# Bias of the expert products: four TensorE products with a row of ones, or a row spread by GpSimd and added by VectorE

## The chip, the cores and the metric

One core of a Trainium2 chip runs the whole kernel. Its engines run at the same time and meet at semaphores: TensorE (PE: matrix products, results in the eight banks of PSUM), VectorE (DVE) and ScalarE (ACT) for element-wise work, GpSimd (POOL) and the queue engine SyncE (SP), which here only issues transfers (DMA). The metric is the device time of one launch, in microseconds, as the median of timed runs. A profiled execution was taken beside them; all rows below come from it.

## The reference, cut to what matters

One layer of a decoder for 520 tokens (512 of a prompt, 8 samples) of width 1024. After two mixers comes a mixture of experts, in which this change lies: each token goes to 4 of 32 experts, and each expert computes for its tokens

```python
hid = xb @ w_gu[e] + b_gu[e]                      # 1024 -> 2048: gate | up
gate = jnp.minimum(hid[..., :D_FF], SWIGLU_LIMIT)
up = jnp.clip(hid[..., D_FF:], -SWIGLU_LIMIT, SWIGLU_LIMIT)
act = (up + 1.0) * gate * jax.nn.sigmoid(SWIGLU_ALPHA * gate)
y = act @ w_dn[e] + b_dn[e]                       # 1024 -> 1024
```

The bias `b_gu` of the first product is what the change is about. All numbers are fp32.

## The kernel before

Three stages (input projection, mixers, routing) end at about 340 us; then comes the expert loop, one block of up to 128 tokens for each of the 32 experts, and then a tail (embedding gate, final norm).

Weights come in fp32 and are used as two parts of a shorter format, whose sum is the weight. A block's weights are 12 pieces of 1 MB (`w_slot`, 128x2048): pieces 0 to 7 are gate/up, 8 to 11 are down. For each piece ScalarE writes the high part (`hi`, line 1491, `pair_hi`), VectorE the rest (`lo`, line 1673, `pair_lo` = piece - high part), and TensorE multiplies tokens' high part and rest by the high part of the weight and tokens' high part by the rest: 12 products of 512 columns for a piece (`gate_up`, lines 1892 and 1895, into banks 0 to 3; `down`, lines 1913 and 1918, into banks 4 and 5). There are four `pair` buffers, so ScalarE and VectorE run at most four pieces ahead of TensorE (semaphore `half_used`). SP loads a piece into its slot as soon as both parts of the slot's last content are written.

The order on each engine is written out by hand. In block b TensorE does: four bias products (line 1884: a stationary tile of ones by the rows of `bias_sb`, which hold the bias's high part and rest), gate/up of b, the transposes of the tokens of b+1 (line 1863), down of b-1, the transposes of the activations of b (line 1874). So between the end of gate/up and the moment when the activations are wanted lie the down products of the block before. In that time ScalarE computes `gate(b)` from banks 0 and 1 (line 1512), VectorE clamps up from banks 2 and 3 (`clamp`, line 1694) and multiplies both (`activate`, line 1704).

GpSimd only issues transfers, in a `Fori` over blocks: `bias(b+1)` (line 1451), `fetch(b+2)` (the table of token numbers, line 1437, then a gather of the tokens' rows, line 1443), `store(b-1)` (another table, line 1456, then a scatter of the results, line 1461). After each of the table loads, the gather and the scatter it waits until the transfer has landed. `fetch(b+2)` also waits for the transposes of b+1, `store(b-1)` for the results.

The function whose parts are named below:

Of the kernel before, what the change touches and what calls it, by code (L numbers as in the profile page):

```python
# [20 lines left out]
F32 = mybir.dt.float32  # L21
# [61 lines left out]
def hybrid_layer(nc, x_prompt, x_sample, cache_k, cache_v, p_prompt, p_sample, g_mix, w_in, ln_v_g,  # L83
# [70 lines left out]
    bias_rows = dram("bias_rows", [2, 4, E, CB], F32)  # L154
# [52 lines left out]
    bias_h = at("bias_h", [E * NQ, 2 * D // NQ], F32R, MAIN + 2 * XT_B + TILES * 2 * CB * 4 + 2048)  # L207
    bias_l = at("bias_l", [E * NQ, 2 * D // NQ], F32R, MAIN + 2 * XT_B + TILES * 2 * CB * 4 + 4096)
# [8 lines left out]
    bias_low, bias_plus_one = sem("bias_low"), sem("bias_plus_one")  # L217
# [4 lines left out]
    z_done, z_read, v_var, v_std, va_ready, bias_cut = sem("z_done"), sem("z_read"), sem("v_var"), sem("v_std"), sem("va_ready"), sem("bias_cut")  # L222
# [57 lines left out]
    with nc.Block() as block:  # L280
        @block.sync
        def _(sp):
# [8 lines left out]
            sp.wait_ge(bias_cut, 1)  # L291
            sp.wait_ge(bias_low, 1)
            for part, rows in enumerate((bias_h, bias_l)):
                sp.dma_start(bias_rows[part].rearrange("q e n -> (q e) n"), rows[:].bitcast(F32)).then_inc(bias_stored, 16)
# [63 lines left out]
        def _(act):  # L358
# [27 lines left out]
            act.wait_ge(bias_plus_one, 1)  # L386
            nc.scalar.activation(bias_h[:], bias_f[:], ACT.Copy).then_inc(bias_cut, 1)
            for w in range(len(IN_COLS)):
                if 2 * w + LEAD < NZ:
                    hi(2 * w + LEAD)  # L390
                for t in range(TILES):
                    R, src = ROWS[t], bank[0:ROWS[t], zbank(w, t), :]
                    act.wait_ge(z_done, TILES * w + t + 1)
                    if w == 1 and t == 0:
                        act.wait_ge(bias_stored, 32)
# [21 lines left out]
        def _(dve):  # L417
# [489 lines left out]
    LATE = MAIN + 2 * XT_B + TILES * 2 * CB * 4 + 2 * D * 4 + 512  # L907
# [72 lines left out]
    with nc.Block() as block:  # L980
# [298 lines left out]
    bias_sb = scratch("bias_sb", [P, 2 * D], F32R)  # L1279
    ones_r = scratch("ones_r", [P, P], F32R)  # L1280
# [6 lines left out]
    xg_clear, ones_ready, xg_landed, bias_landed, idx_in_landed, idx_out_landed, y_stored = (sem(n) for n in (  # L1287
        "xg_clear", "ones_ready", "xg_landed", "bias_landed", "idx_in_landed", "idx_out_landed", "y_stored"))
    xg_turned, xg_hi_ready, xg_lo_ready = sem("xg_turned"), sem("xg_hi_ready"), sem("xg_lo_ready")
    acts_turned, aT_hi_ready, aT_lo_ready = sem("acts_turned"), sem("aT_hi_ready"), sem("aT_lo_ready")  # L1290
    gate_ready, up_read, acts_ready, y_ready = sem("gate_ready"), sem("up_read"), sem("acts_ready"), sem("y_ready")
# [80 lines left out]
    with nc.Block() as block:  # L1372
        @block.sync
        def _(sp):
# [22 lines left out]
            sp.wait_ge(half_used, piece(nb - 1, 0) + 1)  # L1397
            with nc.allow_non_contiguous_dma(reason="a column of gains for each chunk"):
                sp.dma_start(gain_pT[:], g_ple[0].rearrange("(c p) -> p c", p=P)).then_inc(gain_landed, 16)
            sp.dma_start(ple_in_s[:], p_sample[0, :, 0, :]).then_inc(ple_landed, 16)  # L1400
# [9 lines left out]
            down(nb - 1)  # L1410
            sp.dma_start(gain_f[:], g_final.rearrange("(o d) -> o d", o=1).to_broadcast([P, D])).then_inc(gain_landed, 16)
# [19 lines left out]
        def _(pool):  # L1431
# [33 lines left out]
            pool.wait_ge(ones_ready, 1)  # L1465
            bias(0)
            pool.wait_ge(xg_clear, 1)
            fetch(0)
            fetch(1)
            bias(1)  # L1470
            fetch(2)
            bias(2)
            fetch(3)
            store(0)
# [8 lines left out]
        def _(act):  # L1483
# [39 lines left out]
            def turn(b, down):  # L1523
# [5 lines left out]
                if down:  # L1529
                    for k in range(8, 11):  # L1530
                        hi(b, k)
                gate(b)
                if down:
                    hi(b, 11)
                x_hi(b + 1)
# [131 lines left out]
        def _(dve):  # L1667
# [22 lines left out]
            def clamp(b):  # L1690

                dve.wait_ge(half_used, piece(b, 7) + 1)
                for p in range(2):
                    mine(nc.vector.tensor_scalar(up_sb[:, p * CB:(p + 1) * CB], bank[:, 2 + p, :], 1.0 - LIMIT, 1.0 + LIMIT,
                                                 ALU.max, ALU.min), up_read)

            def activate(b):
                if not isinstance(b, int) or b >= 1:
                    dve.wait_ge(acts_turned, b)
                for p in range(2):  # L1700
                    dve.wait_ge(gate_ready, 2 * b + p + 1)
                    dve.wait_ge(up_read, 2 * b + p + 1)
# [4 lines left out]
            def turn(b, down):  # L1707
# [7 lines left out]
                clamp(b)  # L1715
                activate(b)
                if down:
                    lo(b, 11)
                x_lo(b + 1)
# [133 lines left out]
        def _(pe):  # L1853
# [227 lines left out]
```

## Time and profile before

| | us |
|---|---|
| median of 3 timed runs | 1594.67 (1593.73 to 1594.75) |
| the profiled execution | 1594.79 |
| its span, first to last instruction | 1593.2 |
| TensorE busy | 1503.7 (94% of the span) |
| VectorE busy | 1231.5 (77%) |
| ScalarE busy | 1021.2 (64%) |
| GpSimd busy | 185.9 (12%) |

The shares are means over stages with different limits. A busy time is that of instructions in work; issuing a transfer counts little, and waiting for it not at all. A row of the chain of waits tells what stood on the path that ended last; a row of the timeline gives start, duration, engine, line, operation and tiles, and in brackets the idle time of that engine just before, with what ended it.

### The profile page before, as it was taken

How to read it: one execution, taken by the hardware profiler on the slowest of the kernel's cores; microseconds unless marked ns; L12 is line 12 of the kernel's file. 1: busy time of each engine (PE TensorE's matmuls, PEld its weight loads, DVE VectorE, ACT ScalarE, POOL GpSimd, SP SyncE). 2: the span in 40 equal slices, each digit the busy share in tenths (PEclk: the TensorE clock that was granted, in tenths of full speed). 3: DMA queues.
4: the chain of work that ended last, by engine and by line, in shares of the span. 5: the costliest groups of instructions: out<-in, count | busy, mean ns of one | idle time of the engine just before them, and what ended most of it. 6: DMA issues, size and time to landing. Idle time of an engine off the chain costs nothing.

```text
span 1593.2 us, 20999 instructions
## 1 busy us (share of the span) xinstructions
PE 1503.7 (94%) x6907; PEld 1246.7 (78%) x6907; DVE 1231.5 (77%) x1024; ACT 1021.2 (64%) x964; POOL 185.9 (12%) x237
## 2 busy tenths in 40 slices
PE   4997979929999999999999999999999999999898
PEld 4886868817888888888888888888888888888676
DVE  5124451466989999888999998889999989889775
ACT  4224350326777777777777777777777777777645
POOL 7000000131101110111010111110101111100000
PEclk8997559759999999999999999999999999999999
DMA  9321120717999999999999999999999999998631
GB/s 306 122 83 30 40 87 23 280 63 271 393 368 384 365 365 365 372 376 375 371 368 381 360 364 382 373 367 372 374 371 369 367 373 381 368 368 302 249 128 41
DMA packets 109065, 465.90 MB, mean 292 GB/s; under 512 B 19058, under 2 KB 24698, under 8 KB 76266
## 3 DMA queue, kind: packets, MB, share of 16 engines
q1 hardware_dynamic: 93978, 445.24, 74.1%
q0 software_dynamic: 14432, 18.94, 3.4%
q10 hardware_dynamic: 624, 1.31, 0.3%
q8 instruction: 18, 0.29, 0.1%
q14 instruction: 13, 0.11, 0.0%
HBM read 457.50 MB, written 24.96 MB: 303 GB/s over the span
## 4 chain that ended last, share of the span: by engine, by line
PE 74%; DVE 2%; ACT 1%; DMA 1%; issue 0%; DVEq 0%; POOL 0%; SPq 0%; ACTq 0%; POOLq 0%
PE bank L1892 29%; PE bank L1895 14%; PE bank L1913 14%; PE bank L1918 7%; PE bank L78 4%; PE bank L1884 2%; PE bank L1874 2%; PE bank L1863 2%; DMA w_slot<-in_w_dn 1%; PE bank L1976 0%; DVE wg_lo L1819 0%; DVE h_in L1779 0%; ACT wg_hi L1636 0%; DMA xg<-hn_rows,idx_in 0%; ACT pair_hi L1491 0%
## 5 line engine op out<-in xcount | busy, mean ns | idle before, releaser
L1673 DVE TENSOR_TENSOR pair_lo<-w_slot,pair_hi 128x2048 fp32r<-128x2048 f32 x384 | 870.7, 2289 | 115.9 <-ACT pair_hi L1491 115.9
L1491 ACT ACTIVATE pair_hi<-w_slot 128x2048 fp32r<-128x2048 f32 x384 | 737.3, 1922 | 261.7 <-PE bank L1895 176.8
L1892 PE MATMUL bank<-pair_hi,xg_hi 128*128 128x512 f32 x1024 | 274.6, 390 | 0.8 <-issue 0.8
L1892 PE MATMUL bank<-pair_hi,xg_lo 128*128 128x512 f32 x1024 | 274.5, 390 | 0.0
L1895 PE MATMUL bank<-pair_lo,xg_hi 128*128 128x512 f32 x1024 | 273.9, 389 | 0.0
L1892 PEld LDWEIGHTS bank<-pair_hi,xg_hi 128*128 128x128 f32 x1024 | 192.8, 188 | 41.7 <-issue 1.5
L1892 PEld LDWEIGHTS bank<-pair_hi,xg_lo 128*128 128x128 f32 x1024 | 192.8, 188 | 40.1
L1895 PEld LDWEIGHTS bank<-pair_lo,xg_hi 128*128 128x128 f32 x1024 | 192.4, 188 | 40.0
L1913 PE MATMUL bank<-pair_hi,aT_hi 128*128 128x512 f32 x496 | 135.8, 395 | 0.0
L1918 PE MATMUL bank<-pair_lo,aT_hi 128*128 128x512 f32 x496 | 133.0, 390 | 0.0
L1913 PE MATMUL bank<-pair_hi,aT_lo 128*128 128x512 f32 x496 | 132.9, 390 | 0.0
L1918 PEld LDWEIGHTS bank<-pair_lo,aT_hi 128*128 128x128 f32 x496 | 93.1, 188 | 20.0
L1913 PEld LDWEIGHTS bank<-pair_hi,aT_lo 128*128 128x128 f32 x496 | 93.1, 188 | 19.9
L1913 PEld LDWEIGHTS bank<-pair_hi,aT_hi 128*128 128x128 f32 x496 | 90.8, 188 | 17.0
L78 PE MATMUL bank<-half_hi,xT_hi 128*128 128x512 f32 (+1 forms) x240 | 91.4, 381 | 5.9 <-DVE half_lo L254 5.9
L78 PE MATMUL bank<-half_hi,xT_lo 128*128 128x512 f32 (+1 forms) x240 | 91.0, 379 | 0.0
L78 PE MATMUL bank<-half_lo,xT_hi 128*128 128x512 f32 (+1 forms) x240 | 91.0, 379 | 0.0
L254 DVE TENSOR_TENSOR half_lo<-raw,half_hi 128x2048 fp32r<-128x2048 f32 (+1 forms) x12 | 25.4, 2135 | 72.2 <-ACT half_hi L247 72.2
L1443 POOL DMA_INDIRECT xg<-hn_rows,idx_in x33 | 36.8, 1115 | 308.0 <-PE bank L1863 288.2
L1461 POOL DMA_INDIRECT expert_rows<-y_sb,idx_out x32 | 41.0, 1281 | 197.9 <-DMA idx_out<-slot_table 122.3
L1863 PE MATMUL bank<-ident,xg 128*128 128x128 f32 x256 | 34.1, 277 | 28.9 <-DMA xg<-hn_rows,idx_in 28.9
L78 PEld LDWEIGHTS bank<-half_hi,xT_hi 128*128 128x128 f32 x240 | 45.8, 191 | 15.1 <-issue 6.0
(298 smaller groups left out, 1494.1 us busy)
## 6 DMA issues: line engine op xcount, KB each, us to landing
w_slot<-in_w_gu SPq DMA_DIRECT2D x256, 1024.0 KB, 6.9
w_slot<-in_w_dn SPq DMA_DIRECT2D x128, 1024.0 KB, 7.3
raw<-in_w_in SPq DMA_DIRECT2D x3, 2048.0 KB, 23.2
y_in<-expert_rows SPq DMA_DIRECT2D x3, 2048.0 KB, 10.1
raw<-in_w_o SPq DMA_DIRECT2D x2, 2048.0 KB, 8.2
raw<-in_w_ple_gate SPq DMA_DIRECT2D x2, 2048.0 KB, 10.7
uq<-in_x_prompt SPq DMA_DIRECT2D x4, 512.0 KB, 6.9
h_rows<-uq SPq DMA_DIRECT2D x4, 512.0 KB
```

Of the source, the lines that this page charges most:

```text
L78: last = nc.tensor.matmul(out, a(cx), b[:, cw, 0:cols], start=start and i == 0 and j == 0, stop=stop and i == len(chunks) - 1 and j == 2)
L1443: pool.indirect_dma_start(xg[:], None, hn_rows, bass.IndirectOffsetOnAxis(idx_in[:, 0:1], 0), bounds_check=last_token, oob_is_err=False).t ...
L1461: pool.indirect_dma_start(expert_rows, bass.IndirectOffsetOnAxis(idx_out[:, 1:2], 0), y_sb[:], None, bounds_check=last_row, oob_is_err=Fal ...
L1491: nc.scalar.activation(pair_hi[pair(b, k)][:], w_slot[k + down][:], ACT.Copy).then_inc(hi_ready, 1)
L1673: mine(nc.vector.tensor_tensor(pair_lo[pair(b, k)][:], w_slot[k + down][:], pair_hi[pair(b, k)][:].bitcast(F32), ALU.subtract), lo_ready)
L1863: last = nc.tensor.transpose(bank[:, 6 + c // 4, (c % 4) * P:(c % 4 + 1) * P], xg[:, c * P:(c + 1) * P], ident[:])
L1874: last = nc.tensor.transpose(bank[:, 6 + p, c * P:(c + 1) * P], acts[:, p * CB + c * P:p * CB + (c + 1) * P], ident[:])
L1884: nc.tensor.matmul(bank[:, n, :], ones_r[:], bias_sb[:, n * CB:(n + 1) * CB], start=True, stop=False)
L1892: nc.tensor.matmul(bank[:, n, :], x[:, c, :], w_hi[:, n * CB:(n + 1) * CB], start=False, stop=False)
L1895: last = nc.tensor.matmul(bank[:, n, :], xg_hi[:, c, :], w_lo[:, n * CB:(n + 1) * CB], start=False, stop=c == KC - 1)
L1913: nc.tensor.matmul(bank[:, first_bank + s, :], a[:, 2 * j + i, :], w_hi[:, i * D + s * CB:i * D + (s + 1) * CB], start=j == 0 and i == 0 a ...
L1918: last = nc.tensor.matmul(bank[:, first_bank + s, :], aT[0][:, 2 * j + i, :], w_lo[:, i * D + s * CB:i * D + (s + 1) * CB], start=False, s ...
```

## The change

The bias products on TensorE go, and with them the tile of ones, the split of the bias into two parts in the first stage, and `bias`. In their place:

- GpSimd loads the bias of a block as four rows of 512 (`bias_quarters`), spreads each to all 128 partitions (`spread`, four `partition_broadcast`) once VectorE has read the block before, and clamps the up half in SBUF (`clamp`, two `tensor_scalar`).
- VectorE adds the spread bias as it reads banks 2 and 3 (`add_up`), then banks 0 and 1 (`add_gate`); TensorE's next gate/up waits for these reads.
- ScalarE applies its function in place to what VectorE wrote.
- In VectorE's and ScalarE's programs the split of the next block's tokens (`x_lo`, `x_hi`) and that of piece 11 change places with the gate and the product.
- SP issues two small loads of the tail later, behind the last block's down weights.

```diff
@@ GpSimd
-            def bias(b):
+            def bias_quarters(b):
                 e = expert_of(pool, b)
+                for q in range(NQ):
+                    pool.dma_start(bias_row[32 * q:32 * q + 1, :], bias_rows[q, e:e + 1, :] if isinstance(e, int)
+                                   else bias_rows[q, bass.ds(e, 1), :]).then_inc(bias_landed, 16)
+            def spread(b):
                 if not isinstance(b, int) or b >= 1:
-                    pool.wait_ge(half_used, piece(b - 1, 0) + 1)
-                pool.dma_start(bias_sb[0:2, :].rearrange("s (q n) -> s q n", q=NQ).bitcast(F32),
-                               bias_rows[:, :, e, :]).then_inc(bias_landed, 16)
+                    pool.wait_ge(gate_added, 2 * b)
+                    pool.wait_ge(up_added, 2 * b)
+                pool.wait_ge(bias_landed, 16 * NQ * (b + 1))
+                pool.sem_inc(indices_seen, 1)
+                for q in range(NQ):
+                    last = nc.gpsimd.partition_broadcast(bias_sb[:, q * CB:(q + 1) * CB], bias_row[32 * q:32 * q + 1, :], P)
+                last.then_inc(bias_spread, 1)
+                pool.wait_ge(bias_spread, b + 1)
+            def clamp(b):
+                for p in range(2):
+                    pool.wait_ge(up_added, 2 * b + p + 1)
+                    pool.sem_inc(indices_seen, 1)
+                    part = up_sb[:, p * CB:(p + 1) * CB]
+                    nc.gpsimd.tensor_scalar(part, part, 1.0 - LIMIT, 1.0 + LIMIT, ALU.max, ALU.min).then_inc(up_clamped, 1)
+                pool.wait_ge(up_clamped, 2 * (b + 1))
...
             with pool.Fori(2, nb - 1) as b:
-                bias(b + 1)
+                bias_quarters(b + 1)
+                clamp(b)
                 fetch(b + 2)
+                spread(b + 1)
                 store(b - 1)
+            clamp(nb - 1)
@@ ScalarE
-                act.wait_ge(half_used, piece(b, 7) + 1)
-                if not isinstance(b, int) or b >= 1:
-                    act.wait_ge(acts_ready, 2 * b)
                 for p in range(2):
-                    nc.scalar.activation(gate_sb[:, p * CB:(p + 1) * CB], bank[:, p, :], ACT.Gelu_apprx_sigmoid).then_inc(gate_ready, 1)
+                    act.wait_ge(gate_added, 2 * b + p + 1)
+                    part = gate_sb[:, p * CB:(p + 1) * CB]
+                    nc.scalar.activation(part, part, ACT.Gelu_apprx_sigmoid).then_inc(gate_ready, 1)
@@ VectorE
-            def clamp(b):
+            def add_up(b):
                 dve.wait_ge(half_used, piece(b, 7) + 1)
+                dve.wait_ge(bias_spread, b + 1)
                 for p in range(2):
-                    mine(nc.vector.tensor_scalar(up_sb[:, p * CB:(p + 1) * CB], bank[:, 2 + p, :], 1.0 - LIMIT, 1.0 + LIMIT,
-                                                 ALU.max, ALU.min), up_read)
+                    mine(nc.vector.tensor_tensor(up_sb[:, p * CB:(p + 1) * CB], bank[:, 2 + p, :],
+                                                 bias_sb[:, D + p * CB:D + (p + 1) * CB], ALU.add), up_added)
+            def add_gate(b):
+                for p in range(2):
+                    mine(nc.vector.tensor_tensor(gate_sb[:, p * CB:(p + 1) * CB], bank[:, p, :], bias_sb[:, p * CB:(p + 1) * CB],
+                                                 ALU.add), gate_added)
@@ TensorE
-                    pe.wait_ge(gate_ready, 2 * b)
-                    pe.wait_ge(up_read, 2 * b)
-                pe.wait_ge(bias_landed, 16 * (b + 1))
-                for n in range(4):
-                    nc.tensor.matmul(bank[:, n, :], ones_r[:], bias_sb[:, n * CB:(n + 1) * CB], start=True, stop=False)
+                    pe.wait_ge(gate_added, 2 * b)
+                    pe.wait_ge(up_added, 2 * b)
```

How the instructions of one turn of the loop stand on GpSimd, in the kernel before (from the wait of the bias row on; rows ISA without tiles and REGISTER_ALU handle registers):

```order
L1451 ISA [waits half_used]
L1451 DMA bias_sb<-bias_rows 2x4x512
L1437 DMA idx_in<-slot_table 128x2
L1443 DMA xg<-hn_rows,idx_in 128x1024 [waits idx_in_landed,xg_turned]
L1456 ISA [waits xg_landed]
L1456 DMA idx_out<-slot_table 128x2
L1461 DMA expert_rows<-y_sb,idx_out 2080x1024 [waits idx_out_landed,y_ready]
L1475 ISA [waits y_stored]
```

[...]

```order
L1445 DMA bias_row<-bias_rows 1x16x32
...
L1467 ISA [waits up_added]
L1467 TENSOR_SCALAR up_sb<-up_sb 128x512
L1467 TENSOR_SCALAR up_sb<-up_sb 128x512 [waits up_added]
L1431 ISA [waits up_clamped]
L1431 DMA idx_in<-slot_table 128x2
L1437 DMA xg<-hn_rows,idx_in 128x1024 [waits idx_in_landed,xg_turned]
L1456 ISA [waits bias_landed]
L1456 ISA bias_sb<-bias_row 128x512 x4
L1473 ISA [waits bias_spread]
L1473 DMA idx_out<-slot_table 128x2
L1478 DMA expert_rows<-y_sb,idx_out 2080x1024 [waits idx_out_landed,y_ready]
```

The load of the token table (`idx_in`) stood right behind that of the bias row; it now stands behind the clamp, which waits for VectorE's addition and with it for the end of gate/up. The broadcasts stand between the gather and the store.

VectorE around the end of gate/up, before (`pair_lo_2` and `pair_lo_3` are pieces 10 and 11, `pair_lo_0` with `w_slot_0` is the first piece of the next block):

```order
L1673 TENSOR_TENSOR pair_lo_2_108<-w_slot_10_100,pair_hi_2_104 128x2048 [waits hi_ready]
L1694 TENSOR_SCALAR up_sb_2732<-bank 128x512 [waits half_used]
L1704 SCALAR_TENSOR_TENSOR acts_2733<-gate_sb_2731,up_sb_2732 128x512 [waits up_read,gate_ready]
L1673 TENSOR_TENSOR pair_lo_3_109<-w_slot_11_101,pair_hi_3_105 128x2048 [waits hi_ready]
L1679 TENSOR_TENSOR xg_lo_2730<-bank,xg_hi_2729 128x512 [waits xg_hi_ready]
L1673 TENSOR_TENSOR pair_lo_0_106<-w_slot_0_90,pair_hi_0_102 128x2048 [waits hi_ready]
```

And in the changed kernel:

```order
L1696 TENSOR_TENSOR pair_lo_2_106<-w_slot_10_98,pair_hi_2_102 128x2048 [waits hi_ready]
L1717 TENSOR_TENSOR up_sb_2724<-bank,bias_sb_2729 128x512 [waits bias_spread]
L1722 TENSOR_TENSOR gate_sb_2723<-bank,bias_sb_2729 128x512 x2
L1702 TENSOR_TENSOR xg_lo_2722<-bank,xg_hi_2721 128x512 [waits xg_hi_ready]
L1696 TENSOR_TENSOR pair_lo_3_107<-w_slot_11_99,pair_hi_3_103 128x2048 [waits hi_ready]
L1732 SCALAR_TENSOR_TENSOR acts_2725<-gate_sb_2723,up_sb_2724 128x512 [waits up_clamped,gate_ready]
L1696 TENSOR_TENSOR pair_lo_0_104<-w_slot_0_88,pair_hi_0_100 128x2048 [waits hi_ready]
```

Two additions stand where one clamp stood; the product (`acts`) comes last and waits for GpSimd's clamp (`up_clamped`), with the next block's pieces queued behind it.

## Rows read from the trace of the kernel before

**Rows 1.** Stage of the loop: stretch, its length, busy (instructions) by engine, clock, DMA, GB/s.
```profile
422.60:1435.50 1012.90, 1012.90 (x4698) 843.12 (x4697) 911.12 (x571) 767.28 (x574) 118.80 (x143) 1.00 0.98 371
```

**Rows 2.** Chain of waits, one block: start, us, what.
```profile
834.30 1.85 PE bank L1913 x8
...
846.10 0.92 PE bank L1884 x4
847.02 1.81 PE bank L1892 x8
...
868.79 0.87 PE bank L1863 x8
869.67 0.46 PE bank L1913 x2
```

**Rows 3.** VectorE's groups in that block: count, then busy us, mean ns, idle before.
```profile
L1673 DVE TENSOR_TENSOR pair_lo<-w_slot,pair_hi 128x2048 fp32r<-128x2048 f32 x13 | 29.5, 2289 | 3.9 <-ACT pair_hi L1491 3.9
L1679 DVE TENSOR_TENSOR xg_lo<-bank,xg_hi 128x512 fp32r<-128x512 f32 x2 | 1.3, 682 | 0.0
```

**Rows 4.** GpSimd's timeline, one block.
```profile
835.12 1.06 POOL L1443 DMA_INDIRECT xg<-hn_rows,idx_in  x1 [9.11 <-PE bank L1863]
843.29 0.57 POOL L1456 DMA_DIRECT2D idx_out<-slot_table  x1 [7.12 <-DMA xg<-hn_rows,idx_in]
849.54 1.03 POOL L1461 DMA_INDIRECT expert_rows<-y_sb,idx_out  x1 [5.68 <-DMA idx_out<-slot_table]
860.30 0.62 POOL L1451 DMA_DIRECT2D bias_sb<-bias_rows  x1 [9.72 <-issue]
860.95 0.57 POOL L1437 DMA_DIRECT2D idx_in<-slot_table  x1
870.49 1.06 POOL L1443 DMA_INDIRECT xg<-hn_rows,idx_in  x1 [8.97 <-PE bank L1863]
```

**Rows 5.** GpSimd's transfers, whole span: count, KB each, median us from issue to landing.
```profile
idx_in<-slot_table POOLq DMA_DIRECT2D x33, 1.0 KB, 5.9
...
expert_rows<-y_sb,idx_out POOLq DMA_INDIRECT x32, 8.7
```

**Rows 6.** GpSimd's timeline at the loop's start and end.
```profile
346.94 1.41 POOL L1443 DMA_INDIRECT xg<-hn_rows,idx_in  x1 [2.34 <-DMA idx_in<-slot_table]
351.83 0.56 POOL L1437 DMA_DIRECT2D idx_in<-slot_table  x1 [3.49 <-DMA xg<-hn_rows,idx_in]
358.77 1.04 POOL L1443 DMA_INDIRECT xg<-hn_rows,idx_in  x1 [6.38 <-DMA idx_in<-slot_table]
...
1455.40 0.58 POOL L1456 DMA_DIRECT2D idx_out<-slot_table  x1 [3.67 <-DMA expert_rows<-y_sb,idx_out]
...
1499.17 1.02 POOL L1461 DMA_INDIRECT expert_rows<-y_sb,idx_out  x1 [2.26 <-DMA idx_out<-slot_table]
```

**Rows 7.** GpSimd's arithmetic in the first stage, with VectorE's split beside it.
```profile
19.12 1.09 POOL L331 TENSOR_SCALAR_AFFINE_SELECT wsp<-wsp 128x1024 f32<-128x1024 f32 x1 [7.54 <-DMA sink_b<-in_sinks]
20.59 0.40 POOL L337 CAST dist_f<-dist_i 128x256 f32<-128x256 int32 x1
L341 POOL TENSOR_SCALAR alibi<-dist_f x8: 839/862/2908, 21.1 to 29.4; 128x256 f32<-128x256 f32 x8
24.52 2.29 DVE L254 TENSOR_TENSOR half_lo<-raw,half_hi 128x2048 fp32r<-128x2048 f32 x1 [1.92 <-ACT half_hi L247]
```

**Rows 8.** GpSimd's timeline: the first AFFINE_SELECT.
```profile
1.41 0.29 POOL L313 TENSOR_SCALAR_AFFINE_SELECT ident<-ident 128x128 f32<-128x128 f32 x1 [0.24 <-POOL ident L311]
```

**Rows 9.** Chain of waits at the start of the loop.
```profile
341.15 1.76 DVE bias_sb L1726
...
353.62 1.71 PE bank L1884 x4
```

**Rows 10.** SyncE's and ScalarE's timeline at the end of the loop.
```profile
1476.83 0.46 SPq L1411 DMA_DIRECT2D gain_f<-in_g_final  x1
...
1488.17 5.00 ACT L1636 ACTIVATE wg_hi<-raw,gain_pT 128x512 fp32r<-128x512 f32 x8
```

More of the change, by code:

```diff
@@ L289, in _ @@
                 col += cols
[L291 to L294, printed above, removed]
+            sp.wait_ge(bias_plus_one, 1)
+            sp.dma_start(bias_rows.rearrange("q e n -> (q e) n"), bias_f[:]).then_inc(bias_stored, 16)
             for w in range(2):
@@ L1278, in hybrid_layer @@
     y_sb = scratch("y_sb", [P, D])
[L1279 to L1280 removed]
+    bias_sb = scratch("bias_sb", [P, 2 * D])
+    bias_row = scratch("bias_row", [P, CB])
     idx_in = scratch("idx_in", [P, 2], I32)
@@ L1286, in hybrid_layer @@
     hi_ready, lo_ready, half_used = sem("hi_ready"), sem("lo_ready"), sem("half_used")
-    xg_clear, ones_ready, xg_landed, bias_landed, idx_in_landed, idx_out_landed, y_stored = (sem(n) for n in (
-        "xg_clear", "ones_ready", "xg_landed", "bias_landed", "idx_in_landed", "idx_out_landed", "y_stored"))
+    xg_clear, bias_spread, xg_landed, bias_landed, idx_in_landed, idx_out_landed, y_stored = (sem(n) for n in (
+        "xg_clear", "bias_spread", "xg_landed", "bias_landed", "idx_in_landed", "idx_out_landed", "y_stored"))
     xg_turned, xg_hi_ready, xg_lo_ready = sem("xg_turned"), sem("xg_hi_ready"), sem("xg_lo_ready")
     acts_turned, aT_hi_ready, aT_lo_ready = sem("acts_turned"), sem("aT_hi_ready"), sem("aT_lo_ready")
-    gate_ready, up_read, acts_ready, y_ready = sem("gate_ready"), sem("up_read"), sem("acts_ready"), sem("y_ready")
+    gate_added, up_added, gate_ready, acts_ready, y_ready = (sem(n) for n in (
+        "gate_added", "up_added", "gate_ready", "acts_ready", "y_ready"))
+    up_clamped = sem("up_clamped")
     def piece(b, k):
@@ L1394, in _ @@
                 down(b - 1)
[L1397 to L1400, printed above, removed]
             for w in range(2):
@@ L1410, in _ @@
             down(nb - 1)
+            sp.wait_ge(gate_added, 2 * nb)
+            sp.wait_ge(up_added, 2 * nb)
+            with nc.allow_non_contiguous_dma(reason="a column of gains for each chunk"):
+                sp.dma_start(gain_pT[:], g_ple[0].rearrange("(c p) -> p c", p=P)).then_inc(gain_landed, 16)
+            sp.dma_start(ple_in_s[:], p_sample[0, :, 0, :]).then_inc(ple_landed, 16)
             sp.dma_start(gain_f[:], g_final.rearrange("(o d) -> o d", o=1).to_broadcast([P, D])).then_inc(gain_landed, 16)
@@ L1463, in store @@
                 pool.wait_ge(y_stored, 16 * (b + 1))
-            pool.wait_ge(ones_ready, 1)
-            bias(0)
+            bias_quarters(0)
             pool.wait_ge(xg_clear, 1)
             fetch(0)
+            spread(0)
+            bias_quarters(1)
             fetch(1)
-            bias(1)
+            clamp(0)
             fetch(2)
-            bias(2)
+            spread(1)
+            bias_quarters(2)
+            clamp(1)
             fetch(3)
+            spread(2)
             store(0)
             with pool.Fori(2, nb - 1) as b:
-                bias(b + 1)
+                bias_quarters(b + 1)
+                clamp(b)
                 fetch(b + 2)
+                spread(b + 1)
                 store(b - 1)
+            clamp(nb - 1)
             store(nb - 2)
@@ L1531, in turn @@
                         hi(b, k)
+                x_hi(b + 1)
                 gate(b)
@@ L1714, in turn @@
                         lo(b, k)
-                clamp(b)
-                activate(b)
+                add_up(b)
+                add_gate(b)
+                x_lo(b + 1)
                 if down:
                     lo(b, 11)
-                x_lo(b + 1)
+                activate(b)
             def ahead(b):
@@ L1725, in _ @@
             mine(nc.vector.memset(xg[:], 0.0), xg_clear)
-            mine(nc.vector.memset(bias_sb[:].bitcast(F32), 0.0))
-            mine(nc.vector.memset(ones_r[:].bitcast(F32), 1.0), ones_ready)
             ahead(0)
@@ L1741, in _ @@
                 lo(last, k)
-            clamp(last)
+            add_up(last)
+            add_gate(last)
+            lo(last, 11)
             activate(last)
-            lo(last, 11)
             lo(nb, 0, 8)
@@ L1891, in gate_up @@
                         for n in range(4):
-                            nc.tensor.matmul(bank[:, n, :], x[:, c, :], w_hi[:, n * CB:(n + 1) * CB], start=False, stop=False)
+                            nc.tensor.matmul(bank[:, n, :], x[:, c, :], w_hi[:, n * CB:(n + 1) * CB], start=c == 0 and x is xg_hi, stop=False)
                     pe.wait_ge(lo_ready, piece(b, c) + 1)
```

27 lines of the change are left out of this document (10 added, 17 removed).

## The prediction

> **What bounds the kernel now.** I read the stretch of the expert loop first, then the chain of waits inside one block, then what each engine waits for there. From 422.6 to 1435.5 us TensorE is busy in all of the 1012.90 us, at full granted clock [rows 1]. The chain of one block is TensorE alone, from the first down product to the first one of the next block: 869.67 - 834.30 = 35.37 us, of which the four bias products are 0.92 us [rows 2]. So a product that goes shortens the block, as long as nothing else needs over 35.37 - 0.92 = 34.45 us. Three others are near it. The DMA engines show a share of 0.98 [rows 1]. VectorE runs 12 splits of 2289 ns and four pairs of 512 columns at 0.68 us each [rows 3], some 32.9 us. The third is easily overlooked, since GpSimd's instructions are busy about 4 us of a block: its waits. It issues a DMA, waits until it has landed, and goes on, so its program is one serial chain. In one block [rows 4]: gather issued at 835.12, its rows there and the next issue at 843.29 (8.17 us), index table there and scatter issued at 849.54 (6.25), scatter landed and next instruction at 860.30 (10.76), bias row 0.65, then the next index table, issued at 860.95. Only there it has slack: an index table of a block lands 5.9 us after its issue [rows 5], at 866.9, and the gather waits for TensorE's transposes until 870.49. GpSimd's own chain is therefore about 35.4 - 2.8 = 32.6 us; it lies under TensorE's by less than 3 us.
>
> **The change part by part.**
>
> TensorE loses 4 products in each of 32 blocks: 32 x 0.92 = 29.4 us, and a bit more in the first two (1.71 us in block 0) [rows 2, 9].
>
> GpSimd's chain is lengthened, and a piece that was under cover comes out. Per turn of the loop:
> - Transfers that stay: gather 8.17, table and wait 6.25, scatter with the turn of the loop 10.76 = 25.2 us [rows 4].
> - The index table of the gather now stands behind the clamp, and the clamp behind VectorE's addition, which needs the end of the gate/up products. So its landing no longer runs while GpSimd waits for TensorE: 6.9 us with weights streaming (an issue of 0.56 and 6.38 of idle), 3.0 us in a quiet moment (0.6 and 2.34) [rows 6]. If GpSimd is late, the weight loads pause just then, because VectorE stands and frees no slot; I take 3.0.
> - Four bias issues in place of one: 4 x 0.62 = 2.5 us [rows 4].
> - Two clamps of 128x512. A one-input TENSOR_SCALAR of 256 columns takes 862 ns [rows 7]; doubled, 1.72 each, 3.4 us. Below, at the rate of the AFFINE_SELECT (1.09 us for 1024 columns), 1.1 us together; above, two of the slowest row (2908 ns), 5.8.
> - Four broadcasts of 128x512, which no row shows. As cheap as a CAST (0.40 us for 256 columns, so 0.8), they are 3.2 us. But GpSimd and VectorE get in each other's way: the fifth TENSOR_SCALAR, started with the split at 24.52 us, took 2908 instead of 862 ns, until that split was over [rows 7]. In the loop the broadcasts fall among back-to-back splits of the same kind; if every one waits so (2.05 us), they are 11.4 us. I take the middle, 7.3. Below: 4 x 0.55 = 2.2.
> [...]
>
> Sum: 25.2 + 3.0 + 2.5 + 3.4 + 7.3 + 11.8 = 53.2 us, against the 34.45 us that TensorE would need. The chain closes on itself: clamp, table, gather, broadcast, table, scatter, bias rows, next clamp. GpSimd becomes the bound by some 18 us, and TensorE waits for it in this way: the late clamp holds VectorE at the product gate x up; behind it in VectorE's queue stand the four splits of the next block's first weights, and TensorE's transposes of the activations wait for that product. After the clamp it takes 0.7 us for VectorE's product, 0.9 for TensorE's eight transposes and 868.79 - 847.02 = 21.8 for gate/up, 23.4 us in all, to the next end of gate/up [rows 2, 3], and GpSimd is back only 50 us later; it never waits for TensorE, and a fall of TensorE's clock in the pauses would cost nothing.
>
> [...]
> The row of TENSOR_SCALAR gives 3.4 us for the clamps [rows 7]. [...]
>
> VectorE gets one more pair of 0.68 us (two additions for one clamp): 32.9 + 1.4 = 34.3 us. That would be close to a bound at 34.45, and costs nothing at 53. ScalarE's gate now reads what VectorE wrote; that is hidden in the same pause.
>
> Start: the memset of the bias, 1.76 us, stands on the chain ahead of GpSimd's first issue [rows 9] and goes, with that of the ones; GpSimd issues its four bias rows while it would idle. About -3 us, and -2 for block 0's products. Then the first spread and clamp stand between the fetches: up to +8 us. The last turn has no bias issues: -2.5. I book the start and end as 0, within -8 and +10. The two small loads that SP now issues behind the last down weights stand where the final gain is issued, at 1476.83; one is needed at 1488.17 [rows 10], which covers it; the other feeds transposes ahead of the last down products, so a quiet landing of 3.0 us may show: 0 to 3 us. The split of the bias that goes in the first stage stands on no row of the chain: 0 to -2.5 us.
>
> **Sum.** 30 intervals between clamps grow from 35.37 to 53.2: +535 us. The profiled execution took 1594.79 us (span 1593.2, 1.6 around it), 0.1 over the median of the three timed runs: 1594.8 + 535 = 2130 us.
>
> **The rivals.**
> [...]
> *GpSimd keeps up, and TensorE stays the bound.* The gain of 29.4 us and the start give 1594.8 - 32 = 1562 us; if the DMA engines, at 0.98 of 35.37 = 34.7 us, or VectorE's 34.3 with its waits stop it first, 1575. It decides itself at a chain of 34.45 us. [...] Against it: at that pace weights stream as they do now, and then the transfers take what [rows 4] shows.
> [...]
>
> **How the numbers follow.** Forecast (both reloads dear, GpSimd the bound, chain of 46 to 61 us, 1910 to 2360): 0.62. Cheap reloads: 0.22. Dearer: 0.09. GpSimd keeps up: 0.07. The range reaches into the cheap case as far as 1730 and into the dear one as far as 2420. This kernel's time can be told from no change at 0.2%, 3 us. Only the third case is faster, and part of it ends within 0.2%, held back by the DMA engines: faster 0.05, same 0.02, slower 0.93.
>
> **What would show it.** Right: in the loop VectorE's product waits for GpSimd's clamp in every block, for 15 us or more; GpSimd waits for the additions hardly ever; TensorE's block is 46 to 61 us, its busy share about 0.65; idle of several us before the first broadcast and the first clamp with no transfer that explains it; no bias products; the DMA share near 0.65. Wrong: idle of a microsecond at those two places (cheap reloads), broadcasts of under 1 us each (no interference), GpSimd waiting for the additions again (then TensorE is still the bound, and the block is 34.5 us).

## The result, and the profile after

The changed kernel takes 2291.58 us (median of 4 runs, 2288.59 to 2294.82) against 1594.54 us of the kernel before on the same chip: a ratio of 1.437, 95% interval 1.435 to 1.440. It is 697 us slower; the forecast was 535 us slower, with a range up to 2420 us.

The page of the changed kernel, busy time and then the chain by engine:

```profile
PE 1571.3 (69%) x6779; PEld 1271.2 (56%) x6779; DVE 1279.5 (56%) x1085; ACT 1024.3 (45%) x963; POOL 622.7 (27%) x525
...
DMA 31%; issue 31%; POOL 15%; PE 5%; POOLq 2%; DVE 1%; ACT 1%; DVEq 0%; ACTq 0%
```

The 128 bias products are gone (TensorE had 6907 instructions before), and TensorE, which was the bound, is now 5% of the chain. Transfers and "issue" make 62% of it: the chain runs through GpSimd, mostly while GpSimd executes nothing. That answers to [rows 1] and [rows 2], where TensorE was busy throughout. The stage of the loop, one turn of GpSimd in it, and two short stretches of that turn (columns as in [rows 1]):

```profile
428.00:2182.00 1754.00, 1138.25 (x4828) 916.98 (x4829) 1016.12 (x669) 814.68 (x611) 540.56 (x420) 0.80 0.58 224
1007.66:1065.22 57.56, 37.31 (x160) 30.18 (x160) 34.15 (x22) 26.95 (x20) 18.84 (x14) 0.83 0.59 225
1023.98:1032.20 8.22, 8.22 (x38) 6.82 (x37) 8.22 (x5) 5.83 (x4) 0.00 (x0) 1.00 1.00 378
1058.17:1065.22 7.05, 0.00 (x0) 0.00 (x0) 0.00 (x0) 0.00 (x0) 0.00 (x0) 0.50 0.00 1
```

A block takes 57.56 us instead of 35.37. In the last stretch next to nothing happens: no engine is busy, 1 GB/s moves, and the granted clock is 0.50, where the stretch above it has 1.00. This is GpSimd's timeline of that turn, which answers to [rows 4]:

```profile
1007.66 3.96 POOL L1467 TENSOR_SCALAR up_sb<-up_sb 128x512 f32<-128x512 f32 x2 [6.76 <-issue]
1012.40 0.74 POOL L1431 DMA_DIRECT2D idx_in<-slot_table  x1 [0.78 <-POOL up_sb L1467]
1015.38 2.43 POOL L1437 DMA_INDIRECT xg<-hn_rows,idx_in  x1 [2.24 <-DMA idx_in<-slot_table]
1032.20 7.89 POOL L1456 PARTITION_BROADCAST bias_sb<-bias_row  x4 [14.40 <-issue]
1040.87 0.74 POOL L1473 DMA_DIRECT2D idx_out<-slot_table  x1 [0.77 <-POOL bias_sb L1456]
1047.28 1.11 POOL L1478 DMA_INDIRECT expert_rows<-y_sb,idx_out  x1 [5.68 <-DMA idx_out<-slot_table]
1055.82 2.21 POOL L1445 DMA_DIRECT2D bias_row<-bias_rows  x4 [7.43 <-issue]
1065.22 3.96 POOL L1467 TENSOR_SCALAR up_sb<-up_sb 128x512 f32<-128x512 f32 x2 [7.20 <-issue]
```

Three idle times of the turn end with "issue", not with a transfer: 14.40, 7.43 and 7.20 us. Most of the 7.43 is the scatter on its way (6.95 us in the chain). The chain of the same turn parts the other two:

```profile
1015.38 8.07 DMA xg<-hn_rows,idx_in
...
1023.98 8.22 issue
1032.20 7.90 POOL bias_sb L1456 x4
...
1058.17 7.06 issue
1065.22 1.96 POOL up_sb L1467
```

The gather's rows are there at 1023.45, the bias rows long before, and yet the first broadcast starts at 1032.20, 8.22 us after the last step of GpSimd's sequencer; the clamps start 7.06 us after the last such step. The last instructions ahead of those two gaps stand in the sequencer, each of 7 to 37 ns:

```profile
L1456 POOLq MODIFY_POOL_CONFIG  x64: 7/11/16, 348.1 to 2129.6; - x64
L1467 POOLq MODIFY_POOL_CONFIG  x64: 11/37/37, 377.9 to 2159.5; - x64
```

They stand at the places where the order of the changed kernel has its rows `L1456 ISA` and `L1467 ISA` without tiles, two at a time (64 each for 32 blocks). Such a pair with the idle time behind it is called an exchange below; the texts on record call it a reload or an exchange of libraries. The trace shows the instructions and the idle time; what is exchanged it does not show.

The gap ahead of the broadcasts is one of the shorter ones in this turn. In the chain of the whole loop the gaps ahead of the clamps are 6.6 to 7.8 us (7.0 on average) and those ahead of the broadcasts 7.9 to 11.1 us (9.2 on average); the longest, with the broadcasts behind it:

```profile
967.15 11.12 issue
978.27 4.47 POOL bias_sb L1456 x4
```

Who waits because of it (all waits, us in total, times, longest):

```profile
DVE acts L1732 <- POOL up_sb L1467: 634.4, 64, 22.8
PEld bank L1902 <- DVE acts L1732: 613.3, 60, 23.2
PE bank L1902 <- DVE acts L1732: 603.4, 62, 22.7
POOL bias_sb L1456 <- issue: 510.7, 32, 18.9
```

VectorE's product waits 19.8 us per block for the clamp (634.4 us over 32 blocks), TensorE's transposes for the product: the wait that the prediction named.

### The profile page after: what moved, and what is told of

It reads as the page before. It is cut to its first block, busy times and chain, and to the rows that moved or that the text cites. A ratio compares the mean times of both kernels' runs of the same rounds, so it can differ in the third digit from the quotient of the medians.

```text
span 2287.0 us, 21701 instructions
## 1 busy us (share of the span) xinstructions
PE 1571.3 (69%) x6779; PEld 1271.2 (56%) x6779; DVE 1279.5 (56%) x1085; ACT 1024.3 (45%) x963; POOL 622.7 (27%) x525
## 4 chain that ended last, share of the span: by engine, by line
DMA 31%; issue 31%; POOL 15%; PE 5%; POOLq 2%; DVE 1%; ACT 1%; DVEq 0%; ACTq 0%
DMA xg<-hn_rows,idx_in 12%; DMA expert_rows<-y_sb,idx_out 10%; POOL bias_sb L1456 9%; DMA idx_out<-slot_table 7%; POOL up_sb L1467 5%; DMA idx_in<-slot_table 3%; PE bank L78 2%; PE bank L1917 1%; POOLq L1302 1%; POOL bias_row L1445 0%; PE bank L1920 0%; PE bank L1938 0%; PE bank L2000 0%; POOLq L1445 0%; DVE wg_lo L1847 0%
## 5 line engine op out<-in xcount | busy, mean ns | idle before, releaser
L1902 PE MATMUL bank<-ident,acts 128*128 128x128 f32 x248 | 69.1, 434 | 603.4 <-DVE acts L1732 603.4
L1732 DVE SCALAR_TENSOR_TENSOR acts<-gate_sb,up_sb 128x512 f32<-128x512 f32 x64 | 58.3, 911 | 634.4 <-POOL up_sb L1467 634.4
L1902 PEld LDWEIGHTS bank<-ident,acts 128*128 128x128 f32 x248 | 44.3, 217 | 628.9 <-DVE acts L1732 613.3
L1456 POOL PARTITION_BROADCAST bias_sb<-bias_row x128 | 209.0, 1733 | 510.7 <-issue 510.7
L1917 PE MATMUL bank<-pair_hi,xg_hi 128*128 128x512 f32 x1024 | 305.0, 423 | 2.5 <-issue 2.5
L1917 PE MATMUL bank<-pair_hi,xg_lo 128*128 128x512 f32 x1024 | 295.7, 414 | 0.0
L1528 ACT ACTIVATE aT_hi<-bank 128x512 fp32r<-128x512 f32 x62 | 33.7, 594 | 466.2 <-PE bank L1902 466.2
L1467 POOL TENSOR_SCALAR up_sb<-up_sb 128x512 f32<-128x512 f32 x64 | 124.2, 1940 | 242.2 <-issue 239.7
L1445 POOL DMA_DIRECT2D bias_row<-bias_rows x128 | 66.0, 516 | 229.4 <-issue 223.8
L1437 POOL DMA_INDIRECT xg<-hn_rows,idx_in x33 | 76.5, 2319 | 81.8 <-DMA idx_in<-slot_table 76.2
```

The source lines that it names most:

```text
L1437: pool.indirect_dma_start(xg[:], None, hn_rows, bass.IndirectOffsetOnAxis(idx_in[:, 0:1], 0), bounds_check=last_token, oob_is_err=False).t ...
L1445: pool.dma_start(bias_row[32 * q:32 * q + 1, :], bias_rows[q, e:e + 1, :] if isinstance(e, int) else bias_rows[q, bass.ds(e, 1), :]).then_ ...
L1456: last = nc.gpsimd.partition_broadcast(bias_sb[:, q * CB:(q + 1) * CB], bias_row[32 * q:32 * q + 1, :], P)
L1467: nc.gpsimd.tensor_scalar(part, part, 1.0 - LIMIT, 1.0 + LIMIT, ALU.max, ALU.min).then_inc(up_clamped, 1)
L1732: mine(nc.vector.scalar_tensor_tensor(acts[:, cols], gate_sb[:, cols], GATE_MAX, up_sb[:, cols], ALU.min, ALU.mult), acts_ready)
L1902: last = nc.tensor.transpose(bank[:, 6 + p, c * P:(c + 1) * P], acts[:, p * CB + c * P:p * CB + (c + 1) * P], ident[:])
```

## The experiments

Theory: GpSimd's serial chain is the bound, and in it the exchange, twice a turn (8.22 and 7.05 us in the turn above), is the largest added part. Rival: the exchange is cheap, and arithmetic and transfers make the time. A time below without a count of runs is that of one execution.

**AFFINE_SELECT for the clamp.** The clamps are replaced by an operation that keeps every value, so the clamp is left out. In this run no exchange stands in the loop: at the broadcasts' line `MODIFY_POOL_CONFIG` comes twice in all, at 343.9 and 344.0 us (row below), ahead of the first broadcast, and at the AFFINE_SELECT of line 1467 not once. A text on record further down calls it the kernel with one library.

```diff
-                    nc.gpsimd.tensor_scalar(part, part, 1.0 - LIMIT, 1.0 + LIMIT, ALU.max, ALU.min).then_inc(up_clamped, 1)
+                    nc.gpsimd.affine_select(out=part, in_=part, compare_op=ALU.is_ge, fill=0.0, base=0, pattern=[[0, CB]],
+                                            channel_multiplier=0).then_inc(up_clamped, 1)
```

> [...] Theory (GpSimd's serial chain is the bound, and each exchange costs it 7 to 8.5 us): the turn of 57.6 us loses 7.1 + 8.2 us of exchanges and some 2.9 us of clamp, about 39.5 us; a shorter turn streams weights harder and lengthens the transfers, so 39 to 42 us, 1740 to 1810 us in all. Rival 1 (the idle ahead of the broadcasts is the broadcast's own start, or its wait for VectorE): only the exchange ahead of the clamp and the clamp's length go, about 47.5 us, 1990 us. Rival 2 (VectorE's or TensorE's order is the bound, GpSimd only follows): under 2% from 2291 us.

Measured: 1774.56 us. GpSimd's timeline, one turn, and the broadcasts' line (ns, shortest, median, longest):

```profile
1006.17 10.87 POOL L1456 PARTITION_BROADCAST bias_sb<-bias_row  x4 [6.86 <-DMA xg<-hn_rows,idx_in]
...
1032.91 1.19 POOL L1467 TENSOR_SCALAR_AFFINE_SELECT up_sb<-up_sb 128x512 f32<-128x512 f32 x2
...
1047.96 10.37 POOL L1456 PARTITION_BROADCAST bias_sb<-bias_row  x4 [7.35 <-DMA xg<-hn_rows,idx_in]
```

```profile
L1456 POOL PARTITION_BROADCAST bias_sb<-bias_row x128: 797/2805/2967, 353.4 to 1638.7; - x128
L1456 POOLq MODIFY_POOL_CONFIG  x2: 11/11/11, 343.9 to 344.0; - x2
```

The broadcast now starts when the gather has landed, and the turn is 41.8 us. Of the 697 us, 517 went with the exchanges (with 2.8 us a turn of cheaper clamps in it). The remaining 180 us are GpSimd's too: without exchanges VectorE's product still waits for it in nearly every block:

```profile
DVE acts L1733 <- POOL up_sb L1467: 162.1, 30, 9.0
```

**Exchanges alone.** The kernel before, with its bias products, gets a tiny clamp (`one`) ahead of the gather's index table and a tiny broadcast (`two`) ahead of the store's, 32 columns each, on tiles of their own.

```diff
...
                 bias(b + 1)
+                one(2 * b - 4)
                 fetch(b + 2)
+                two(2 * b - 3)
                 store(b - 1)
```

> The kernel before, bias products and all, with a TENSOR_SCALAR of 128x32 behind the bias row and a broadcast of 128x32 behind the gather added in each of the 29 turns of GpSimd's loop, on tiles that nothing else uses. Nothing on the other engines changes. Theory: each exchange of libraries costs 7 to 8.5 us of GpSimd's chain, which was 32.6 us: 32.6 + 2 x 8.2 + some 2.5 us for the two operations and their semaphores = about 51 us a turn, somewhat less if the transfers speed up, 1980 to 2070 us in all, TensorE waiting for gathered tokens. Rival (the exchange is cheap, the 7 to 8 us come from the long clamps and broadcasts or their collision with VectorE): the chain is about 35 us, 1595 to 1625 us.

Measured: 1931.06 us, so 336 us for 29 turns, 11.6 each; below what was expected, and far from no effect. GpSimd's timeline:

```profile
1023.53 0.36 POOL L1457 TENSOR_SCALAR tiny<-tiny 128x32 f32<-128x32 f32 x1 [7.99 <-issue]
...
1041.30 0.31 POOL L1463 PARTITION_BROADCAST tiny<-tiny  x1 [12.51 <-issue]
```

Work of 0.67 us, with a pair of `MODIFY_POOL_CONFIG` ahead of each operation (58 at each of the two lines, in 29 turns), brings 20.5 us of idle. Not all of it shows in the time: part of the 12.51 us is the gather's own landing, and GpSimd had slack before. This was the miss: the size was summed as if every transfer kept its length, but the gather's index table lands in 2.2 us at the median instead of 5.9 [rows 5], the scatter in 8.0 instead of 8.7. What TensorE waits for was a miss as well: not the gathered tokens, as expected, but the next bias row, whose load stands behind both exchanges in GpSimd's turn:

```profile
PE bank L1902 <- DMA bias_sb<-bias_rows: 281.6, 27, 16.2
```

**Index table ahead of the clamp.** In the changed kernel the gather's index table is issued before the clamp (`table`), so that it lands meanwhile; `fetch` then only waits for it and gathers.

```diff
...
                 bias_quarters(b + 1)
+                table(b + 2)
                 clamp(b)
                 fetch(b + 2)
```

> [...] Theory (serial chain of GpSimd): 2.98 us from the table's issue to the gather become an issue of 0.74 us, the turn is 2.2 us shorter, 2291 - 30 x 2.2 = about 2225 us. Rival (VectorE or TensorE is the bound): no change, within 8 us of 2291 us.

Measured: 2298.69 us, no gain: the theory missed, and what the rival named, no change, came out. GpSimd's timeline, and VectorE's in the same turn:

```profile
1008.78 3.96 POOL L1469 TENSOR_SCALAR up_sb<-up_sb 128x512 f32<-128x512 f32 x2 [6.97 <-issue]
1013.80 3.06 POOL L1439 DMA_INDIRECT xg<-hn_rows,idx_in  x1 [1.06 <-issue]
1031.15 10.06 POOL L1458 PARTITION_BROADCAST bias_sb<-bias_row  x4 [14.29 <-issue]
```

```profile
1023.46 16.43 DVE L1703 TENSOR_TENSOR pair_lo<-w_slot,pair_hi 128x2048 fp32r<-128x2048 f32 x7
1041.24 1.29 DVE L1724 TENSOR_TENSOR up_sb<-bank,bias_sb 128x512 f32<-128x512 f32 x2 [1.36 <-POOL bias_sb L1458]
```

From the clamps' start the broadcasts begin after 22.37 us instead of 24.54, but take 10.06 instead of 7.89: both end 32.43 us after the clamp's start. In both kernels that is 1.32 us after VectorE's last split (1041.21 - 1039.89 here; 1040.09 - 1038.77 in the changed kernel, from this row of its VectorE):

```profile
1022.34 16.43 DVE L1696 TENSOR_TENSOR pair_lo<-w_slot,pair_hi 128x2048 fp32r<-128x2048 f32 x7
```

In every turn of the loop in both kernels the broadcasts end 0.7 to 2.7 us behind VectorE's last split. So the stretch from clamp to spread is here as long as VectorE's run of eleven splits, and the 2.2 us that GpSimd's chain saved came back as longer broadcasts. A larger saving is not all given back: with AFFINE_SELECT the broadcasts end before the run does (in the first turn above at 1017.04 against 1021.25), and the turn is shorter. Beside splits a broadcast takes 2.8 us (the median with AFFINE_SELECT, 2805 ns), here 2.5 us (10.06 for four).

**Spread ahead of the clamp.** In the changed kernel the broadcasts are put where VectorE stands still.

```diff
...
                 bias_quarters(b + 1)
+                spread(b + 1)
                 clamp(b)
                 fetch(b + 2)
-                spread(b + 1)
                 store(b - 1)
```

> The changed kernel with the four broadcasts for the next block put ahead of the clamps in each turn; the same work, the same two exchanges of the quiet kind. Theory (a broadcast is cheap by itself, and took 2 to 2.8 us only because VectorE's run of splits held it; ahead of the clamps VectorE stands still, since its product waits for them): the four take 3.2 to 4 us as their shortest rows (0.80 us each), everything GpSimd does is then one row of waits, bias 2.2, exchange 7, broadcasts 3.2, latency 0.8, exchange 7, clamps 4, latency 0.8, idx_in 3, gather 8.1, table 6.4, scatter 8.5 = 51 us a turn against 57.6: about 2100 us, 2060 to 2150. Rival (the broadcast's length is its own, whatever VectorE does): the turn stays at 55 or more, 2190 to 2290 us.

Measured: 2308.29 us. The mechanism held and the forecast of time fell. The broadcasts' line, then two rows of GpSimd's timeline and four pieces of the chain:

```profile
L1456 POOL PARTITION_BROADCAST bias_sb<-bias_row x128: 793/799/805, 359.1 to 2141.5; - x128
```

```profile
1076.02 2.80 POOL L1456 PARTITION_BROADCAST bias_sb<-bias_row  x4 [11.66 <-issue]
...
1108.47 8.81 POOL L1478 DMA_INDIRECT expert_rows<-y_sb,idx_out  x1 [4.89 <-DMA idx_out<-slot_table]
```

```profile
1051.51 9.05 DMA expert_rows<-y_sb,idx_out
...
1063.88 4.59 DMA bias_row<-bias_rows
...
1068.92 7.10 issue
...
1079.30 6.89 issue
```

All 128 broadcasts now take 0.80 us. From clamp to clamp the turn is 57.47 us (1028.72 to 1086.19): spread and its exchange are 6.5 us shorter, but the bias rows' landing, 4.6 us, which had run beside clamp and gather, now stands on the chain, and the scatter takes 2.1 us more. Over the 28 inner turns of the loop it is 58.7 us on average, against 58.1 in the changed kernel, and the scatter lands 10.5 us after its issue at the median, against 7.4. That it is longer because it meets VectorE's run was not tried by itself; the issue of 8.81 us above ends 0.9 us behind VectorE's last split. The rival (the broadcast's length is its own) is refuted, although the time came out above even its range. The two exchanges, 7.10 and 6.89, are there again.

**Clamp on VectorE.** The clamp moves to VectorE, SBUF to SBUF, behind the two additions; no exchange is left in the loop (at the broadcasts' line `MODIFY_POOL_CONFIG` comes twice in all, at 344.1 and 344.2 us).

```diff
+            def clamp(b):
+                dve.wait_ge(up_added, 2 * (b + 1))
+                for p in range(2):
+                    part = up_sb[:, p * CB:(p + 1) * CB]
+                    mine(nc.vector.tensor_scalar(part, part, 1.0 - LIMIT, 1.0 + LIMIT, ALU.max, ALU.min), up_clamped)
...
```

> The changed kernel with the clamp on VectorE, between two tiles in SBUF, instead of on GpSimd: GpSimd runs only broadcasts and DMA issues, so nothing is exchanged in the loop. Theory (GpSimd's row of waits is still the bound): the turn of the kernel with one library was 41.5 us, less its two clamps of 0.62 us and their latency 0.8, so 39.5 us, 30 turns at 4.1 us over before: about 1720 us, 1690 to 1750. Rival (GpSimd falls behind the loop's own work, and VectorE with two clamps more of about 0.4 us or TensorE with 34.45 us sets the turn): 1570 to 1625 us.

Measured: 1737.05 us, within what the theory gave; but the terms of the turn moved. Three turns from 933.17 to 1053.61 are 37.1, 45.8 and 37.6 us, 40.1 on average; in the last of them the gather takes 17.05 us from issue to landing and the broadcasts 2.79, where with AFFINE_SELECT they were 9.3 (median) and 10.4 to 10.9. Both clamps together take 0.75 us on VectorE, 3.96 on GpSimd:

```profile
1002.74 0.75 DVE L1715 TENSOR_SCALAR up_sb<-up_sb 128x512 f32<-128x512 f32 x2
```

**And both tables early.** The same, with both index tables issued at the head of GpSimd's turn; gather and store otherwise as in `fetch` and `store`.

```diff
                 bias_quarters(b + 1)
-                fetch(b + 2)
+                pool.dma_start(idx_in[:], slot_table[bass.ds((b + 2) * P, P), :]).then_inc(idx_in_landed, 16)
+                pool.dma_start(idx_out[:], slot_table[bass.ds((b - 1) * P, P), :]).then_inc(idx_out_landed, 16)
+                pool.wait_ge(idx_in_landed, 16 * (b + 3))
...
                 spread(b + 1)
-                store(b - 1)
+                pool.wait_ge(idx_out_landed, 16 * b)
...
```

> The kernel with the clamp on VectorE, and both table loads issued at the head of GpSimd's turn, so that the store no longer waits 6.4 us for its own. Theory: GpSimd's turn of 39.5 us falls by those 6.4 us to 33, below VectorE's and TensorE's own work; VectorE has twelve splits of 2.21 us and ten halves of 0.4 to 0.64 us, 33.5 us, TensorE 34.45 us without the bias products, so the turn is 34.5 to 36 us and the time 1570 to 1620 us. Rival (the broadcasts, held by VectorE's splits, and the gather follow each other so late that the product waits anyway): 1650 us or more.

Measured: 1580.88 us; moving the two issues takes 156 us off. Run again, beside the kernel before:

> The kernel with the clamp on VectorE and both table loads at the head of GpSimd's turn once more, for an interval. By its trace VectorE is its bound, 952 us busy of 970 us of the loop with splits of 2.37 us against 2.29 us beside the broadcasts, a turn of 34.85 us where the kernel without bias products had 34.47: 30 turns by 0.4 us above that kernel's 1566.6 us is 1579 us; 1576 to 1584. Rival (the single run was a lucky one, and the broadcasts' hold on VectorE makes it no faster than before): 1590 us or more.

Measured: 1580.75 us (6 runs, 1579.09 to 1603.98), ratio 0.991, interval 0.990 to 0.993: the idea of the change, in this form, is at the median faster than the kernel before, by 0.9%. Two of the six are not: they took 1595.44 and 1603.98 us. The chain by engine, first of the run of 1580.88 us, then of the one of 1595.44:

```profile
DVE 43%; issue 22%; PE 5%; ACT 5%; DMA 2%; DVEq 1%; POOL 1%; ACTq 0%; SPq 0%; POOLq 0%
DMA 40%; POOL 17%; issue 10%; PE 7%; DVE 2%; POOLq 2%; ACT 1%; DVEq 0%; ACTq 0%
```

In the second, GpSimd's chain is the bound again: from 1090 us on its four broadcasts take 9.9 to 10.5 us instead of 6.8, and its turn some 36.6 us instead of 34.8. GpSimd has little room in this form; what tips it over was not tried. In the first run's loop (busy by engine as above), and VectorE's splits there (count, busy, mean ns):

```profile
430.00:1400.00 970.00, 969.12 (x4453) 796.62 (x4453) 952.17 (x669) 736.25 (x559) 388.17 (x332) 1.00 0.96 376
```

```profile
L1694 DVE TENSOR_TENSOR pair_lo<-w_slot,pair_hi 128x2048 fp32r<-128x2048 f32 x335 | 772.8, 2365 | 17.8 <-ACT pair_hi L1513 17.8
```

There VectorE is the bound: it is busy for 952 of 970 us, with splits of 2365 ns on average, beside broadcasts, against 2289 before [rows 3].

**What the products are worth.** The kernel before without its bias products; the bias is left out of the result.

```diff
-                for n in range(4):
-                    nc.tensor.matmul(bank[:, n, :], ones_r[:], bias_sb[:, n * CB:(n + 1) * CB], start=True, stop=False)
...
```

> The kernel before without the four bias products (the bias is left out of the result), all loads and waits kept: the ceiling of any version that takes them off TensorE. Theory (TensorE alone bounds the loop before): 32 x 0.92 + 1.7 us less, about 1563 us. Rival (the DMA engines, at a share of 0.98 in the loop, allow no block under 34.7 us): 1575 us or more.

Measured: 1566.64 us, ratio 0.982, interval 0.981 to 0.984. Its loop:

```profile
422.60:1400.00 977.40, 977.40 (x4537) 813.53 (x4536) 902.85 (x567) 757.05 (x565) 115.82 (x143) 1.00 0.98 382
```

28 us is all that taking the products off TensorE can bring. TensorE alone was the bound: with its products gone the DMA engines, at the same share of 0.98, move 382 GB/s instead of 371.

**Half of it.** From the kernel before only the up half leaves TensorE: two bias products stay, the up half's row is spread in four pieces of 256 columns, VectorE adds and clamps, both tables stand at the head.

```diff
...
-                for n in range(4):
+                for n in range(2):
                     nc.tensor.matmul(bank[:, n, :], ones_r[:], bias_sb[:, n * CB:(n + 1) * CB], start=True, stop=False)
...
```

> The kernel before with only the up half of the bias taken off TensorE: two of the four bias products stay (gate), the up half's row is spread by GpSimd in four broadcasts of 256 columns, VectorE adds it as it reads the banks and clamps in SBUF, and both table loads stand at the head of GpSimd's turn. Theory (TensorE alone bounds the loop, and VectorE and GpSimd have room for this much): 0.46 us a block come back, 33 blocks, 15 us, with VectorE at 32.5 us of 34.9: 1580 us, 1574 to 1590. Rival (VectorE's splits are late for TensorE by the time added to VectorE, 0.8 us a block and the broadcasts' hold on it): 1594 us or above, up to 1625.

Measured: 1579.49 us (4 runs), ratio 0.991, interval 0.989 to 0.993. Its loop, and the chain by engine:

```profile
430.00:1400.00 970.00, 970.00 (x4504) 807.53 (x4503) 915.04 (x612) 745.11 (x557) 436.23 (x363) 1.00 0.98 376
```

```profile
PE 74%; DVE 2%; ACT 1%; DMA 1%; issue 0%; POOL 0%; DVEq 0%; SPq 0%; ACTq 0%; POOLq 0%
```

Half the products give half the 28 us, and TensorE stays the bound. As a control, the earlier tables alone, in the kernel before:

> The kernel before with nothing changed but GpSimd's turn: both table loads stand at its head, bias products and all other work as before. Theory (TensorE alone bounds the loop of before, so the 14 us of the up-half kernel are its 66 products taken away, and not the earlier tables): no change, 1590 to 1598 us. Rival (the earlier tables, with the gather or the store that they bring forward, gave part of it): 1580 to 1588 us.

Measured: 1592.87 us, ratio 1.000, interval 0.999 to 1.001. The gain is the products.

## Why the prediction was right, and where its sizes were off

The sign, the bound and the way TensorE is made to wait came out as forecast. The turn from 1007.66 to 1065.22, from the rows above, against the working of the prediction:

| part of GpSimd's turn | forecast | measured |
|---|---|---|
| gather, table of the store, scatter | 25.2 | 23.6 (8.60 + 6.41 + 8.54) |
| index table of the gather | 3.0 | 3.0 |
| four bias issues | 2.5 | 2.4 |
| two clamps | 3.4 | 4.7 (3.96, and 0.78 until the next issue) |
| four broadcasts | 7.3 | 8.7 (7.89, and 0.78) |
| two exchanges | 11.8 | 15.3 (8.22 and 7.05) |
| sum | 53.2 | 57.6 |

- *Two exchanges* were the step with the largest error: 3.5 us in this turn, 4.4 on average over the loop (7.0 and 9.2 us). No run shows a reload of code, the term behind the 11.8 us of the sum; that was an estimate, twice the 5.9 us in which an index table lands [rows 5]. In its place the runs showed idle time behind `MODIFY_POOL_CONFIG`: 6.6 to 7.8 us ahead of the clamps, with nothing else going on, and 7.9 to 11.1 ahead of the broadcasts, while weights stream and VectorE splits them. That it is cheap (the case with a chance of 0.22) is refuted by the two experiments on the exchange: 517 us less without it (2.8 us a turn of that by cheaper clamps), 336 us more with it alone. The idle time of 0.24 us ahead of the first AFFINE_SELECT [rows 8], with a pair of the same instructions ahead of it, was no measure of it.
- *Broadcasts* were placed between 3.2 and 11.4 us, by the split that held a TENSOR_SCALAR [rows 7]. Both ends exist: 2.80 us for four where VectorE stands, 10.4 to 10.9 in the midst of its splits. In the loop of the changed kernel they are 4.5 to 8.1, 6.6 on average, since VectorE's run ends before they do. That the middle of the two ends, 7.3, came so close is luck: a start 2.2 us earlier, with the early table, made them 10.06.
- *Clamps*: 1.94 us each for 512 columns; doubling the row of 256 [rows 7] gave 1.72. Not counted was the 0.78 us from the end of GpSimd's arithmetic to its next issue, twice a turn.
- *The index table's landing* in a quiet moment, 3.0: right, and for the reason given; weights stood still (DMA share 0.01 from 1012.40 to 1015.38).
- *The number of intervals*: 32 blocks have 31 intervals between clamps, not 30, which is 22 us. From the first clamp, 384.94, to the last, 2166.4, an interval is 57.5 us on average: 31 x (57.5 - 35.37) = 685 us. That leaves 9 us of the profiled execution's 693.8 for start and end, inside the -8 to +10 booked as 0.
- *GpSimd's slack before*: from 866.9 to 870.49 are 3.6 us, not 2.8; the 0.8 us from a table's landing to the next issue were taken off without being named.
- *What would show it*: the product's wait, 19.8 us, was to be 15 or more; the block, 57.5, 46 to 61; TensorE's share in the loop, 1138 of 1754, 0.65, as named; the DMA share 0.58, named 0.65. The clock fell to 0.50 in the pause from 1058.17 to 1065.22 (0.80 on average over the loop, 1.00 before [rows 1]) and cost nothing, since in the loop no wait of GpSimd ends with TensorE.

The prediction's picture was a single chain, and the experiment with the early table shows that this is not quite it: from clamp to spread VectorE's run is as long as GpSimd's chain, so the 2.2 us cut there was worth nothing, while the exchange, a longer piece, was worth its removal. The sum was right there, but not that every term of it can be saved by itself.

## What to carry to other kernels

An engine that is 12% busy may have no room at all: count its waits as a chain, and put every wait for a transfer behind work that runs anyway. Before a second kind of GpSimd arithmetic goes into a loop, look in a trace for idle time behind `MODIFY_POOL_CONFIG` where its kinds alternate (7.0 and 9.2 us a turn here, for TENSOR_SCALAR and broadcast; none for AFFINE_SELECT and broadcast), and move one kind to another engine if it is there; here that and two issues moved forward turned 44% slower into 0.9% faster at the median, with two of seven executions no faster than before. And price an idea by its ceiling first: taking the products away without a substitute showed 28 us, against a chain that had under 3 us a turn to spare.

## What the runs showed of the hardware that was not expected

- An exchange took 6.6 to 7.8 us in the quiet stretches of the changed kernel (5.5 to 7.9 with the spread first, where little else was at work) and 7.9 to 11.1 where TensorE, VectorE and the weight loads were at work, on each alternation of TENSOR_SCALAR and broadcast; with the tiny operations up to 12.5. MODIFY_POOL_CONFIG of 7 to 37 ns is its only trace among the instructions; otherwise it is in the profile only as idle time that ends with "issue". Which of the other engines' work makes it longer was not tried.
- A broadcast of 512 columns takes 0.80 us alone and 2.8 us (median) beside back-to-back splits, and the splits in turn grow from 2.29 to 2.37 us on average: both sides pay.
- Issuing a gather or a scatter, 1.06 and 1.03 us in [rows 4], can take 8.8 to 10.6 us beside such a run. In the kernel with the clamp on VectorE the gather (first row) ends 0.9 us after VectorE's run (second):

```profile
1024.91 10.26 POOL L1437 DMA_INDIRECT xg<-hn_rows,idx_in  x1 [5.97 <-DMA idx_in<-slot_table]
```

```profile
1018.75 15.50 DVE L1682 TENSOR_TENSOR pair_lo<-w_slot,pair_hi 128x2048 fp32r<-128x2048 f32 x7
```

It does so in nearly every second turn of that loop; in the others it takes 1.5 to 2.5 us, once 5.95, beside the same kind of split. What parts the two cases was not tried and stays open.
